# Norm factors held by quarters of the tokens, and one weighted one-hot row moved from ScalarE to VectorE in the last six gate groups

## The edit

The sums of a norm are formed by quarters: four products, each with 32 columns of ones and 136 tokens, write four groups of 32 partitions, so that root and reciprocal work on 128 x 136 instead of 128 x 544. Four further products with one column of the identity spread the factors to all partitions again, into the summing bank, from which VectorE then reads them. In norms 1 and 3 VectorE adds up the squares of tiles 0 to 6 after the residual additions, and TensorE sums two tiles at the end in place of eight. Norm 2 may begin its sums while the expert outputs are still being added. LayerNorm's centring reads the mean from PSUM without a scaling step ahead of it. In gate groups 42 to 47 of each layer ScalarE makes two weighted rows and VectorE six.

```diff
+QUAD = NT // 4
+ACT_OF = [ACT_OH if _g < ND // 8 - 6 else ACT_OH - 1 for _g in range(ND // 8)]
-        SUMS = [PA[0], PB[0], PA[0], PB[0]]
+        SUMS = [PB[0], PB[0], PA[0], PB[0]]
+        def quarter(pair, g):
+            return pair[:, g // 2, (g % 2) * QUAD:(g % 2 + 1) * QUAD]
...
                 if n == 2:
-                    pe.wait_ge(s_ya, KC + 1)
+                    pe.wait_ge(s_ya, 3)
                 for k in range(KC):
                     norm_sum(n, k)
+                norm_spread(n)
+            def quarter_sums(out, src, first, last):
+                for g in range(4):
+                    m = T.matmul(out[32 * g:32 * g + 32, 0, 0:QUAD], ones[:, 0:32], src[:, g * QUAD:(g + 1) * QUAD],
+                                 start=first, stop=last)
+                return m
+            def spread(out, factor):
+                for g in range(4):
+                    m = T.matmul(quarter(out, g), ident[:, 32 * g:32 * g + 1].to_broadcast([P, P]), factor,
+                                 start=True, stop=True)
+                return m
...
                 pe.wait_ge(s_sq, 8 * n + k + 1)
-                for a in range(2):
-                    m = T.matmul(SUMS[n][:, a, 0:HALF], ones, HF[n][:, k, a * HALF:(a + 1) * HALF],
-                                 start=(k == 0), stop=(k == KC - 1))
+                m = quarter_sums(SUMS[n], HF[n][:, k, :], k == 0, k == KC - 1)
...
+            def norm_added(n):
+                pe.wait_ge(s_sqa, (KC - 2) * (n // 2 + 1))
+                quarter_sums(SUMS[n], HF[n][:, 0, :], True, False)
+                norm_sum(n, KC - 1)
+                norm_spread(n)
+            def norm_spread(n):
+                pe.wait_ge(s_rec, n + 1)
+                spread(SUMS[n], root[:, 0:QUAD]).then_inc(s_bc, 1)
...
                 proj(T_OUT + i, i == 0, "mix")
-                if i >= SUM_LAG:
-                    norm_sum(1, i - SUM_LAG)
-            for k in range(KC - SUM_LAG, KC):
-                norm_sum(1, k)
+            norm_added(1)
...
-                for a in range(2):
-                    m = T.matmul(PB[1][:, a, 0:HALF], ones, hf_conv[:, k, a * HALF:(a + 1) * HALF],
-                                 start=(k == 0), stop=(k == KC - 1))
+                m = quarter_sums(PB[1], hf_conv[:, k, :], k == 0, k == KC - 1)
             m.then_inc(s_vs, 1)
+            pe.wait_ge(s_crr, 1)
+            spread(PB[1], root[:, 0:QUAD]).then_inc(s_cbc, 1)
...
-                A.activation(tok2(root[:, :]), both(SUMS[n]), ACT.Sqrt, bias=eps, scale=1.0 / D)\
+                A.activation(root[:, 0:QUAD], SUMS[n][:, 0, 0:QUAD], ACT.Sqrt, bias=eps, scale=1.0 / D)\
...
-                for j in range(ACT_OH):
+                for j in range(ACT_OF[16 * n + q]):
...
-                ch.step(V.reciprocal(root[:, :], root[:, :]))
-                for k in range(KC + 2):
+                V.reciprocal(root[:, 0:QUAD], root[:, 0:QUAD]).then_inc(s_rec, 1)
+                dve.wait_ge(s_bc, n + 1)
+                for k in range(KC + 1):
                     if k < KC:
-                        V.scalar_tensor_tensor(out=HF[n][:, k, :], in0=xt[:, k, :], scalar=pc(GN[n], k),
-                                               in1=root[:, :], op0=ALU.mult, op1=ALU.mult).then_inc(s_hf, 1)
-                    if k >= 2:
-                        lo_parts([HF[n][:, k - 2, :]], f"n{n}", k - 2)
+                        V.scalar_tensor_tensor(out=tok2(HF[n][:, k, :]), in0=tok2(xt[:, k, :]), scalar=pc(GN[n], k),
+                                               in1=both(SUMS[n]), op0=ALU.mult, op1=ALU.mult).then_inc(s_hf, 1)
+                    if k >= 1:
+                        lo_parts([HF[n][:, k - 1, :]], f"n{n}", k - 1)
...
-                for j in range(ACT_OH, 8):
+                for j in range(ACT_OF[16 * n + q], 8):
...
                     V.tensor_tensor(tok2(xt[:, i, :]), tok2(xt[:, i, :]), both(PA[(t0 + i) % 2]), ALU.add)\
                         .then_inc(s_res, 1)
+                    if 1 <= i < KC - 1:
+                        dve.wait_ge(s_sq, 8 * n + i + 1)
+                        if i >= 2:
+                            dve.wait_ge(s_sqa, (KC - 2) * (n // 2) + i - 1)
+                        V.tensor_tensor(HF[n][:, 0, :], HF[n][:, 0, :], HF[n][:, i, :], ALU.add).then_inc(s_sqa, 1)
...
-            ch.step(V.tensor_scalar(tok2(sg[:, 0, :]), both(PB[0]), 1.0 / D, None, ALU.mult))
             for k in range(KC):
-                V.tensor_tensor(cv[:, k, :], cv[:, k, :], sg[:, 0, :], ALU.subtract).then_inc(s_cen, 1)
+                V.scalar_tensor_tensor(out=tok2(cv[:, k, :]), in0=both(PB[0]), scalar=-1.0 / D, in1=tok2(cv[:, k, :]),
+                                       op0=ALU.mult, op1=ALU.add).then_inc(s_cen, 1)
             dve.wait_ge(s_cr, 1)
-            ch.step(V.reciprocal(root[:, :], root[:, :]))
+            V.reciprocal(root[:, 0:QUAD], root[:, 0:QUAD]).then_inc(s_crr, 1)
+            dve.wait_ge(s_cbc, 1)
             for k in range(KC):
-                V.scalar_tensor_tensor(out=cv[:, k, :], in0=cv[:, k, :], scalar=pc("lng", k), in1=root[:, :],
-                                       op0=ALU.mult, op1=ALU.mult).then_inc(s_ln, 1)
+                V.scalar_tensor_tensor(out=tok2(cv[:, k, :]), in0=tok2(cv[:, k, :]), scalar=pc("lng", k),
+                                       in1=both(PB[1]), op0=ALU.mult, op1=ALU.mult).then_inc(s_ln, 1)
```

More of the change, by code:

```diff
@@ L421, in build @@
         s_root = sem("norm_root_ready")
+        s_rec = sem("norm_reciprocal_ready")
+        s_bc = sem("norm_factor_spread")
+        s_sqa = sem("squares_added_up")
         s_hf = sem("normed_ready")
@@ L608, in build @@
         s_cr = sem("ln_root_ready")
+        s_crr = sem("ln_reciprocal_ready")
+        s_cbc = sem("ln_factor_spread")
         s_ln = sem("ln_ready")
@@ L1088, in _ @@
                 proj(T_PW2 + i, i == 0, "ln")
[L1089 to L1092, removed]
+            norm_added(3)
             retrieval(1)
@@ L1506, in _ @@
             act.wait_ge(s_vs, 1)
-            A.activation(tok2(root[:, :]), both(PB[1]), ACT.Sqrt, bias=eps, scale=1.0 / D).then_inc(s_cr, 1)
+            A.activation(root[:, 0:QUAD], PB[1][:, 0, 0:QUAD], ACT.Sqrt, bias=eps, scale=1.0 / D).then_inc(s_cr, 1)
             for k in range(KC):
@@ L2067, in _, with residual @@
             lo_parts([hO[:, h, :] for h in range(4)], "mix", 4)
-            def residual(t0, base):
+            def residual(t0, n):
                 for i in range(KC):
@@ L2073, in residual @@
                         .then_inc(s_res, 1)
-            residual(T_OUT, 0)
+                    if 1 <= i < KC - 1:
[3 more added lines that the diff above has]
+                        V.tensor_tensor(HF[n][:, 0, :], HF[n][:, 0, :], HF[n][:, i, :], ALU.add).then_inc(s_sqa, 1)
+            residual(T_OUT, 1)
             retrieval(0)
@@ L2145, in _ @@
             dve.wait_ge(s_ms, 1)
-            ch.step(V.tensor_scalar(tok2(sg[:, 0, :]), both(PB[0]), 1.0 / D, None, ALU.mult))
             for k in range(KC):
-                V.tensor_tensor(cv[:, k, :], cv[:, k, :], sg[:, 0, :], ALU.subtract).then_inc(s_cen, 1)
+                V.scalar_tensor_tensor(out=tok2(cv[:, k, :]), in0=both(PB[0]), scalar=-1.0 / D, in1=tok2(cv[:, k, :]),
+                                       op0=ALU.mult, op1=ALU.add).then_inc(s_cen, 1)
             dve.wait_ge(s_cr, 1)
-            ch.step(V.reciprocal(root[:, :], root[:, :]))
+            V.reciprocal(root[:, 0:QUAD], root[:, 0:QUAD]).then_inc(s_crr, 1)
+            dve.wait_ge(s_cbc, 1)
             for k in range(KC):
-                V.scalar_tensor_tensor(out=cv[:, k, :], in0=cv[:, k, :], scalar=pc("lng", k), in1=root[:, :],
-                                       op0=ALU.mult, op1=ALU.mult).then_inc(s_ln, 1)
+                V.scalar_tensor_tensor(out=tok2(cv[:, k, :]), in0=tok2(cv[:, k, :]), scalar=pc("lng", k),
+                                       in1=both(PB[1]), op0=ALU.mult, op1=ALU.mult).then_inc(s_ln, 1)
             lo_parts([cv[:, k, :] for k in range(KC)], "ln")
-            residual(T_PW2, 8)
+            residual(T_PW2, 3)
             retrieval(1)
```

## The program it belongs to

```python
def rms_norm(x, g):
    return x * lax.rsqrt(jnp.mean(x * x, axis=-1, keepdims=True) + NORM_EPS) * g

for l in range(2):
    h = rms_norm(x, norm_mix_g[l])
    m = even_mixer(h, ...) if l % 2 == 0 else conv_mixer(h, ...)
    x = x + m
    x = x + peer(rms_norm(x, norm_ffn_g[l]), peer_w_q[l], peer_keys[l], peer_u[l], peer_v[l])

# conv_mixer, behind the depthwise convolution c:
mu = mean(c); var = mean((c - mu) ** 2)
ln = (c - mu) * lax.rsqrt(var + NORM_EPS) * conv_ln_g + conv_ln_b
y = silu(ln) @ conv_w_pw2

# peer: for each token and head 16 of 128*128 experts are chosen; the gates of the chosen
# experts are spread into a dense matrix [expert, token] for 384 of the tokens:
# G[k1, k2, token] = sum over chosen (onehot(k1) * gate) x onehot(k2)
```

## Where the time went without the edit

| | |
|---|---|
| median time of 3 runs | 3299.76 us (3299.53 to 3302.24) |
| profiled execution | 3297.21 us |
| its span in the trace | 3295.4 us |
| TensorE matmul busy | 3166.6 us (96%) |
| VectorE busy | 2683.4 us (81%) |
| ScalarE busy | 1400.8 us (43%) |
| chain that ended last | PE 79%, DVE 15%, DMA 2%, ACT 2%, issue 1% |

### One profiled run, no edit

The page is one execution under the profiler, slowest core; times in us unless marked ns, Lnnn a source line. Parts: engine busy times, 40 slices in busy tenths (PEclk is TensorE's granted clock), DMA queues, the critical chain, the costliest instruction groups (busy, mean ns, idle before and its releaser), DMA issues.

```text
span 3295.4 us, 48953 instructions
## 1 busy us (share of the span) xinstructions
PE 3166.6 (96%) x18217; PEld 2888.5 (88%) x18217; DVE 2683.4 (81%) x5383; ACT 1400.8 (43%) x2317; POOL 1215.7 (37%) x778
## 2 busy tenths in 40 slices
PE   8999999999999999999989989999999999999999
PEld 7888898999888888888879478999988888888888
DVE  6756389988888888888859937999878888888887
ACT  4753225887333333333333242288843333333332
POOL 2222322000555555555542032300035545555554
PEclk9997999999999999999999989999999999999999
DMA  3112223656999999999941422345599999999997
GB/s 128 57 58 68 86 82 96 214 206 231 380 380 361 369 358 368 359 368 359 367 138 56 14 84 71 97 155 209 208 329 381 367 361 367 356 371 356 371 357 262
DMA packets 425212, 807.82 MB, mean 245 GB/s; under 512 B 234176, under 2 KB 259328, under 8 KB 421504
## 3 DMA queue, kind: packets, MB, share of 16 engines
q1 hardware_dynamic: 317920, 444.73, 40.2%
q0 software_dynamic: 94560, 344.45, 28.1%
q10 hardware_dynamic: 12496, 15.51, 2.3%
HBM read 729.52 MB, written 76.08 MB: 244 GB/s over the span
## 4 chain that ended last, share of the span: by engine, by line
PE 79%; DVE 15%; DMA 2%; ACT 2%; issue 1%; POOL 0%; ACTq 0%; DVEq 0%; SPq 0%
PE bank L947 31%; PE bank L935 28%; PE bank L682 10%; PE bank L912 5%; DVE cv L2127 4%; DMA raw<-in_stream 1%; DVE oh L1762 1%; PE bank L824 1%; PE bank L869 1%; PE bank L669 1%; DVE oh L1757 1%; PE bank L840 1%; DVE hl L1546 0%; DVE eidx L1641 0%; DVE root L1535 0%
## 5 line engine op out<-in xcount | busy, mean ns | idle before, releaser
L935 PE MATMUL bank<-hh,ring 128*128 128x384 f32 x4096 | 1088.4, 339 | 0.0
L947 PE MATMUL bank<-ring,wh 128*128 128x512 f32 x3072 | 828.4, 391 | 4.1 <-DVE wl L1789 4.1
L2184 POOL DMA_INDIRECT rows<-in_utab,gidx x320 | 449.0, 1403 | 963.7 <-DVE gidx L1703 572.4
L1771 DVE TENSOR_TENSOR ring<-raw,ring 128x1024 fp32r<-128x1024 f32 x494 | 602.5, 1223 | 229.3 <-ACT ring L1108 228.8
L935 PEld LDWEIGHTS bank<-hh,ring 128*128 128x128 f32 x4096 | 744.5, 189 | 6.5 <-issue 0.4
L1108 ACT ACTIVATE ring<-raw 128x1024 fp32r<-128x1024 f32 x598 | 623.8, 1052 | 232.4 <-DMA raw<-in_stream 83.1
L935 PE MATMUL bank<-hl,ring 128*128 128x384 f32 x2048 | 687.4, 336 | 0.0
L947 PEld LDWEIGHTS bank<-ring,wh 128*128 128x128 f32 x3072 | 574.3, 188 | 115.8 <-DVE ring L1771 4.7
L2184 POOL DMA_INDIRECT rows<-in_vtab,gidx x320 | 491.5, 1536 | 368.0 <-DVE acc L1811 315.5
L682 PE MATMUL bank<-hh,ring 128*128 128x272 f32 x2752 | 492.9, 298 | 52.9 <-DVE hl L1546 46.7
L1201 ACT ACTIVATE ga<-bank 128x384 f32<-128x384 f32 x256 | 124.2, 485 | 941.8 <-PE bank L935 940.2
(11 more groups left out here) (321 smaller groups left out, 2887.3 us busy)
## 6 DMA issues: line engine op xcount, KB each, us to landing
raw<-in_stream SPq DMA_DIRECT2D x342, 512.0 KB, 5.4
raw<-in_vtab SPq DMA_DIRECT2D x256, 512.0 KB, 6.8
gt<-gate_matrix SPq DMA_DIRECT2D x256, 192.0 KB, 8.7
gate_matrix<-stage SPq DMA_DIRECT2D x20, 2048.0 KB, 9.9
units_ahead<-ga SPq DMA_DIRECT2D x96, 192.0 KB, 4.0
gv_rest<-units_ahead SPq DMA_DIRECT2D x64, 192.0 KB, 8.1
gate_matrix<-stage ACTq DMA_DIRECT2D x4, 2048.0 KB, 9.2
gv_first<-units_ahead SPq DMA_DIRECT2D x32, 192.0 KB, 6.8
```

Of the source, the lines that this page charges most:

```text
L935: m = T.matmul(unit_bank(e), w[:, ring_slot(t), k * P:(k + 1) * P], h[:, k, 0:ND], start=(k == 0 and i == 0), stop=(k == KC - 1 and i == 2))
L947: m = T.matmul(psum[c][:, a, :], w[:, v_n % WSLOT, c * P:(c + 1) * P], v[:, ring_slot(t), 512 * a:512 * a + 512], start=(v_n == 0 and i == ...
L1771: V.tensor_tensor(ring_lo[:, ring_slot(t), :], raw[raw_buffer(t)][:], ring_hi[:, ring_slot(t), :].bitcast(F32), ALU.subtract).then_inc(s_l ...
L2184: nc.gpsimd.indirect_dma_start(out=rows[:, g % ROW_SLOTS, :], out_offset=None, in_=vtab if is_v else utab, in_offset=bass.IndirectOffsetOn ...
```

## A guess before measuring

Around the norms nothing overlaps, so their whole chain is on the path. Savings of 5 x (3.1 - 1.5) = 8, plus 8 + 6 + 9 + 2, and 0.7, less 1 gates and 1 clock: 3268 us, range 3259 to 3280.

## Timing with the edit

Faster: a run takes 1.0% less time than it did.

| | before | after |
|---|---|---|
| median time | 3301.0 us (4 runs, 3299.53 to 3302.6) | 3267.73 us (4 runs, 3265.18 to 3269.44) |
| ratio | | 0.9898, 95% interval 0.9881 to 0.9916 |
| span in the trace | 3295.4 us | 3264.6 us |

A forecast was written before the change was run, and what follows sets the result against it.

The forecast's parts named there:

- 34 us from the norms: All five norms: 8 us net from root, reciprocal and spread, plus 8 + 6 + 9 + 2 for sums; LayerNorm's scaling 0.7.
- 1 us for the gates: Twelve gate groups: one row of 0.345 us moves to VectorE; 1 us of cost taken.
- 1 us for the clock: TensorE: 1 us of cost taken for a colder clock behind quieter norms.
- Root and reciprocal on a quarter of the columns: Each of five norms: reciprocal to 0.9 us, root to about 0.3, saving 3.1 us.
- The spread at 1.2 us: Each of five norms: eight added full-width passes of 136 columns cost 1.2 us, with hand-offs 1.5.
- Narrow products overlap, and the sums then keep pace with the squares: Norm 2 and LayerNorm: 32-column products overlap four deep; sums end about 1 us behind the last square, saving 8 and 6.
- Norm 2 was forecast at 9.6 us: Last expert output to first sigmoid: some 8 us from the sums, plus 3.1 from root and reciprocal, less 1.5 for the spread.
- Norms 1 and 3, 6.2 us each: Five sums of 0.92 us leave TensorE's order before the last projection ends, 4.6 us each; three others hidden behind ScalarE.
- a way to the other side: VectorE's waits for squares delay residuals that free projection banks; with other adverse effects about 3307 us; chance of slower 0.03.
- Norm 0, 3.6 us forecast: Norm 0: 2 us despite its tie to x's arrival and two weight copies, plus 3.1 less 1.5.
- LayerNorm, 8.3 us forecast: LayerNorm: sums save some 6 us, the removed scaling step 0.7, root and reciprocal 3.1 less 1.5 for the spread.
- The gate rows: Twelve gate groups: up to 4 us back if VectorE paces, a little gained if ScalarE does; 1 us of cost taken.

## Afterwards

### Why the direction and the total were right, and several steps were not

**The total came out to 0.3 us because misses cancelled.** The forecast was 34 us from the norms, less 1 us for the gates and 1 us for the clock. With the norms' part alone (three weighted rows left on ScalarE in all groups) the kernel took 3272.32 us against 3299.41, about 26 us by the ratio; stage by stage the traces show 22.4 us for the norms. With the gate part alone (the norms as before) it took 3294.43 us against 3299.41, which is about 4 us gained. About 2 us of the profiled difference lie in input projections that the change leaves alone. The main cause of the gain is shown: in each norm TensorE, ScalarE and VectorE work one after another while the projections stand still, and the change takes time out of that chain. That norms' part gave 26 of the 33 us.

**Root and reciprocal on a quarter of the columns: right in size.** The reciprocal went from 3.56 to 1.01 us, the root from 0.72 to 0.38, 2.9 us against 3.1 forecast.

**The spread at 1.2 us: right only at the full clock.** It took 1.19 us where the granted clock was 1.00 (2.4 GHz), 1.44 at a mean of 0.79, and 2.19 at 0.50 (1.2 GHz), in the LayerNorm and norm 3. TensorE had been busy for 4.5 of the 7.9 us ahead of it in the LayerNorm and for 0.8 of 5.2 in norm 3. In norm 2 it had been busy for 3.5 of 7.2 us, and the clock was full. That was the luck of one execution: with the norms' part alone, the code of norm 2 being the same, the spread there took 2.20 us at 0.50. From the root's start to the first tile read norms 0 and 3 gained only 0.6 us each and norm 1 1.4, where 1.6 was forecast. The Trainium skill, TensorE: Matmul & The Clock Gate, Part 1: The HAM clock gate, says that half speed is TensorE's default state and that activity lifts it; the trace agrees in kind, with 0.50 granted in the spreads of the LayerNorm and norm 3.

**Narrow products overlap, and the sums then keep pace with the squares: right.** In norm 2 the sums ended 0.5 us behind the last square. The Trainium skill, TensorE: Matmul & The Clock Gate, Part 3: Packing small matmuls, says that products into different groups of 32 output columns run at once and puts three of them at 2.38 times the speed. The trace agrees in kind: from first start to last end, at the full clock, eight full-width passes of 136 columns took 1.19 us and eight narrow ones of the same length 0.44.

**Norm 2 was forecast at 9.6 us and gave 4.7: the step that failed most.** Three terms were wrong. First, the forecast took 8 of the 9.3 us of sums as saved. But the last square ended 2.6 us behind the start of these sums, and in the changed kernel it still ends 2.7 us behind the last addition to x: that stayed on the path. Behind the last square the sums had gone on for 6.7 us, so 1 us behind the squares would have saved 5.7. The root now starts 1.3 us behind the last square, and from the last addition to x to the root's start 9.37 us became 3.99. What sets those 1.3 us is the table load for the root, 1.28 us, which had run beside TensorE's sums before and now stood alone. Loading that table ahead of the squares let the root start 0.7 us sooner. The Trainium skill, ScalarE: Activation LUTs, What ACT_TABLE_LOAD costs, gives about 1283 ns for the load itself, as the trace has it, and about 1380 ns more to drain the engine. Here the measurement decides: the last square ended at 1683.03 us and the root started at 1684.34, with room for the load alone. Second, ScalarE waited 2.08 us for a weight tile's load ahead of the first scaled tile, and VectorE's first low part took 2.43 us instead of 0.71 while GpSimd was at work on such a tile: from the root to the last copy only 0.2 us were gained, where 1.6 were forecast. Third, around this norm something does overlap: the start of the convolution hangs on the stream of weight tiles, 20 us from the last copy to the first sigmoid, 1 us more than before. With the weight tiles placed behind the scaled ones, the scaled ones were ready 2.5 us sooner and the sigmoid came 8.6 us later. The change also lets norm 2's sums begin while x is still being added up, and no run separates that from the narrow products. In the kernel before the sums began 1.2 us behind the end of the first square, so the earlier start alone can be worth that at most.

**Norms 1 and 3, 6.2 us each: right for norm 1 (6.5), by two errors; half right for norm 3 (3.4).** Four sums of 0.92 us stand ahead of the last residual addition, not five, which makes 3.7 us. In norm 1 the other four were not hidden: the root started 3.7 us behind the last projection before and 2.3 us after. In norm 3 they were hidden, as the root starts 3.7 us behind the last projection both times, with a weight copy of 1.04 us and the table load of 1.28 in between; with that load placed ahead, 2.3 us. The forecast priced both alike. In its profile norm 3 lost a further 1.7 us in the projection: VectorE waits for a square before it makes the third residual addition, and ScalarE was held up until 1918.3 us by a weight tile's load, so TensorE stood still for 1.4 us. The addition started 12.7 us behind the second instead of 6.0. With the sums left on TensorE in narrow form, this loss did not occur. It also did not occur in three other kernels with VectorE's additions, where the third addition came 10.4 to 10.8 us behind the second and the projection lost nothing; in a fourth, with the root's table loaded early, it lost 1.0 us. With the norms' part alone norm 3's stretch gave 4.5 us instead of 3.4. So the loss differs between executions; that it hangs on when the weight tile lands is read from one of them. Waits of VectorE for squares were named in the forecast as a way to the other side.

**Norm 0, 3.6 us forecast, 0.6 measured.** The root started at 17.3 us before and after, since x's load, squares, two weight copies and the table load ahead of it do not hang on TensorE's sums; shorter sums could bring nothing there. The 2 us given for it were wrong.

**LayerNorm, 8.3 us forecast, 7.2 measured.** Behind the last square the root came after 1.3 us instead of 5.7, which is 4.4 us where 6 were forecast; the 1.3 us are again the table load, no longer hidden. From the root to the last low part 0.7 us were gained instead of 1.6, by the spread at the low clock. Another 2.2 us came ahead of the last square, where only the scaling step of 0.7 was forecast. Of these, 1.2 are the first subtraction of the mean, which took 1.90 us before and 0.71 after; no run shows why.

**The gate rows: the sign was wrong.** The forecast left open which engine paces the last six groups and took 1 us of cost. VectorE is the busier engine over the span (81% against 43%), but in these groups it was not the pacing one: ScalarE's steps of 0.97, 1.26 and 1.00 us followed one another without a gap, 3.08 us a round with their small overlaps, and VectorE waited. With two rows on ScalarE a round took 2.67 us, now set by VectorE.

### What to carry to other kernels

When a long step leaves a chain of waits, look for what ran beside it: the next price is not zero but that of the work it hid, here a table load, squares and a weight tile's DMA. Count what it saves from the last thing it waited for, not from its own start. Read the pace of a group of rounds from one round of its timeline, for the busy shares of the span can name the wrong engine. Price each occurrence of a helper at its own place: the same norm gave 0.6, 6.5, 4.7 and 3.4 us, by the clock, the tables and the queues around it. And compare a stretch in several executions before explaining a microsecond of it.

### What the runs showed of the hardware

- The spread of 8 passes of 128 x 136 took 1.19, 1.44 and 2.19 us at granted clocks of 1.00, 0.79 and 0.50. In norm 2 the same spread took 1.19 us in one run and 2.20 in another, so its price differs between executions.
- Norm 2's 32 full-width passes of 272 columns took 9.3 us at a granted clock of 0.81 and 7.6 at 1.00, in two runs with the same norms.
- A narrow sum between two projection tiles costs more than its own 0.37 us: the tile beside it went from 6.04 to 6.23 us.
- VectorE's reciprocal took 3553 ns for 544 columns and 1003 for 136, some 6.3 ns for each further column; the scaling of 544 columns took 777 to 787 ns in norms 1 and 3.
